# Alternating high-part and low-part products in the wide FFN chunks, and turning the row factors one unit earlier

## The edit

In every unit of a wide chunk the low-part product now follows right behind its high-part product (same bank, same weight tile), where before all eight high-part products came first and all eight low-part ones second. TensorE waits for `lo_done` once, ahead of the unit, instead of for `hi_done` ahead and `lo_done` in the middle. The order of tiles and banks changes too: the banks are innermost in the first three units of each chunk and the row tiles in the last; before, the banks were innermost in chunk 0 and the row tiles in the others. The second chunk waits for all of its other banks at its start, not ahead of the bank that needs it. The turn of the row factors stands ahead of the last unit of chunk 0, where before it stood behind it.

```diff
--- before.py
+++ after.py
@@ -2652,8 +2652,7 @@
             chunk("o1", x_hi, x_lo, ready=first_half("norm2", "o", "o1"))
 
 
-            def wide_chunk(name, i, hidden, chunk_slot, others_free, layer=None, step=None, ready=lambda kt: None,
-                           order=range(4)):
+            def wide_chunk(name, i, hidden, chunk_slot, others_free, layer=None, step=None, ready=lambda kt: None):
 
                 d = CHUNKS.at(chunk_slot, 0, layer)
                 if i == 0:
@@ -2661,27 +2660,25 @@
                     others_free(0)
                 elif i == 1 and step is None:
                     wait(pe, acc_free[(d + 1).slot(2)], (d + 1).lap(2))
+                    others_free(1)
                 else:
                     wait(pe, wide_free, HIDDEN.at(hidden, i - 1, layer, step, 2))
                 banks = [side[:, m, :] for side in wide_sides(chunk_slot, i, layer) for m in range(2)]
                 for unit in range(U):
                     n = UNITS.at(name, i * U + unit, layer, step, 2 * U)
-                    products = ([(q, m) for q in range(UNIT_K) for m in range(4)] if i == 0 else
-                                [(q, m) for m in order for q in range(UNIT_K)])
-                    for q, m in products:
+                    if unit < U - 1:
+                        order = [(q, m) for q in range(UNIT_K) for m in range(4)]
+                    else:
+                        order = [(q, m) for m in range(4) for q in range(UNIT_K)]
+                    for q, m in order:
                         kt = unit * UNIT_K + q
-                        if m == 0 and i == 0:
+                        if m == 0:
                             ready(kt)
-                        if (q, m) == products[0]:
-                            wait(pe, hi_done, n + 1)
-                        if i == 1 and step is None and unit == 0 and q == 0 and m >= 2:
-                            others_free(m)
-                        pe.matmul(banks[m], w_hi[:, n.slot(SPLIT), q, m * P:(m + 1) * P], x2[:, kt, :],
-                                  start=kt == 0, stop=False)
-                    wait(pe, lo_done, n + 1)
-                    for q, m in products:
-                        kt = unit * UNIT_K + q
-                        mm = pe.matmul(banks[m][:, S:], w_lo[:, n.slot(SPLIT), q, m * P:(m + 1) * P], x2[:, kt, 0:S],
+                        if m == 0 and q == 0:
+                            wait(pe, lo_done, n + 1)
+                        cols = slice(m * P, (m + 1) * P)
+                        pe.matmul(banks[m], w_hi[:, n.slot(SPLIT), q, cols], x2[:, kt, :], start=kt == 0, stop=False)
+                        mm = pe.matmul(banks[m][:, S:], w_lo[:, n.slot(SPLIT), q, cols], x2[:, kt, 0:S],
                                        start=False, stop=kt == KD - 1)
                     mm.then_inc(unit_used, 1)
 
@@ -2691,7 +2688,7 @@
                     if side == 0:
                         free(SCORES, score_free, "taps", 0)
                     else:
-                        turn_read(pe, "norm2", 2 + (TURNS.at("norm2", 2).slot(2) + side) % 2)
+                        turns_read(pe, "norm2", 4)
                 wide_chunk("f0", i, "ff", "d0", others_free, None, step, ready)
 
             ff_chunk(0, ready=second_half("norm2", "o"))
@@ -2743,23 +2740,26 @@
             def swiglu(f, layer, first=lambda kt: None, last=lambda kt: None):
 
                 def others_free(side):
-                    if side == 2 + factors_in:
+                    if side == 1:
                         turn_read(pe, f"L{f}_r", 0, layer)
-                    elif side:
                         turn_read(pe, *(norm_turn(layer, 3) if f == "a" else ("Lb_norm", 3, layer)))
                     elif f == "b":
                         free(SCORES, score_free, "Lsum", 3, layer)
                     else:
                         free(SCORES, score_free, "Latt", 0, layer)
 
-                def up_chunk(i, step=None, ready=lambda kt: None, order=range(4)):
-                    wide_chunk(f"L{f}_up0", i, f"L{f}_hid", f"L{f}_up0", others_free, layer, step, ready, order)
-
-                factors_in = TURNS.at(f"L{f}_r", 0, layer).slot(2)
-                up_chunk(0, ready=first)
-                wait(pe, s_r_rows, Count(2 * layer + 1 + int(f == "b")))
-                turned(f"L{f}_r", 0, [r_rows[:, t, :] for t in range(TT)], layer)
-                up_chunk(1, order=(0, 1, 3 - factors_in, 2 + factors_in))
+                def up_chunk(i, step=None, ready=lambda kt: None):
+                    wide_chunk(f"L{f}_up0", i, f"L{f}_hid", f"L{f}_up0", others_free, layer, step, ready)
+
+                def first_and_factors(kt):
+
+                    first(kt)
+                    if kt == KD - UNIT_K:
+                        wait(pe, s_r_rows, Count(2 * layer + 1 + int(f == "b")))
+                        turned(f"L{f}_r", 0, [r_rows[:, t, :] for t in range(TT)], layer)
+
+                up_chunk(0, ready=first_and_factors)
+                up_chunk(1)
                 with pe.Fori(0, (UPS - 3) // 2) as j:
                     for i in (2, 3):
                         up_chunk(i, j)
```

## What the kernel has to compute

```python
h = h + jnp.square(jax.nn.relu(hn @ w_ff1[l])) @ w_ff2[l]          # first block
...
def _swiglu_ffn(x, w_gate_up, w_down):
    g, u = jnp.split(x @ w_gate_up, 2, axis=-1)
    return (jax.nn.silu(g) * u) @ w_down
...
for i in range(DEPTH_2):
    h = h + 0.5 * _swiglu_ffn(_rms_norm(h, ffn1_norm[i]), ffn1_w_gate_up[i], ffn1_w_down[i])
    ...                                                             # mixer
    h = h + 0.5 * _swiglu_ffn(_rms_norm(h, ffn2_norm[i]), ffn2_w_gate_up[i], ffn2_w_down[i])
```

## Where the time went without the edit

| | |
|---|---|
| time, median of 3 | 1401.89 us (1401.8 to 1402.26) |
| profiled execution | 1402.26 us, span 1400.5 us |
| TensorE matmul busy | 1389.4 us (99%), 8156 matmuls |
| VectorE busy | 981.0 us (70%) |
| ScalarE busy | 840.0 us (60%) |
| granted TensorE clock | 0.998 of full speed |
| chain that ended last | PE 99% |
| high-part products of wide chunks | 832 + 448 + 384 = 1664, into `acc`, `pair`, `turns` |
| HBM traffic | 177 GB/s over the span |

### Profiler output for the unedited kernel

How to read it: one execution, slowest core, us unless ns; L and a number is a source line. 1 busy time by engine, 2 the same in 40 slices (tenths; PEclk the granted TensorE clock), 3 DMA queues, 4 the chain that set the end, 5 groups by cost and what they waited for, 6 DMA issues and landing times.

```text
span 1400.5 us, 21697 instructions
## 1 busy us (share of the span) xinstructions
PE 1389.4 (99%) x8156; PEld 1170.0 (84%) x8156; DVE 981.0 (70%) x1319; ACT 840.0 (60%) x1267; POOL 21.2 (2%) x32
## 2 busy tenths in 40 slices
PE   9999999999999999999999999999999999999997
PEld 8777788888888888887888888888888878888886
DVE  5877866775657776568876765677775678777745
ACT  7688756554356554477765554565554677655544
POOL 1100000000000000000000000000000000000000
PEclk9999999999999999999999999999999999999999
DMA  9833565655566665543566665566555424766650
GB/s 318 304 97 105 164 197 167 199 193 192 189 186 208 189 185 195 151 151 103 161 200 192 193 202 191 166 197 191 186 191 161 155 93 145 210 188 193 204 187 31
DMA packets 129581, 249.62 MB, mean 178 GB/s; under 512 B 8488, under 2 KB 11904, under 8 KB 129504
## 3 DMA queue, kind: packets, MB, share of 16 engines
q1 hardware_dynamic: 126912, 240.52, 55.3%
q0 software_dynamic: 2240, 7.73, 1.7%
q10 hardware_dynamic: 352, 0.32, 0.1%
HBM read 247.49 MB, written 1.05 MB: 177 GB/s over the span
## 4 chain that ended last, share of the span: by engine, by line
PE 99%; DVE 0%; ACT 0%; DMA 0%; issue 0%
PE acc L2336 16%; PE acc L2338 16%; PE acc L2337 16%; PE acc L2679 14%; PE pair L2679 7%; PE acc L2684 7%; PE turns L2679 6%; PE pair L2684 4%; PE turns L2684 3%; PE turns L2349 3%; PE pair L2800 2%; PE pair L2378 1%; PE turns L2403 1%; PE turns L2467 0%; PE pair L2410 0%; PE pair L2448 0%
## 5 line engine op out<-in xcount | busy, mean ns | idle before, releaser
L1401 DVE TENSOR_TENSOR w_lo<-stage,w_hi 128x1024 fp32r<-128x1024 f32 (+2 forms) x462 | 550.4, 1200 | 231.2 <-ACT w_hi L737 225.1
L737 ACT ACTIVATE w_hi<-stage 128x1024 fp32r<-128x1024 f32 (+2 forms) x462 | 477.7, 1043 | 306.3 <-PE acc L2338 203.4
L2679 PE MATMUL acc<-x,w_hi 128*128 128x512 f32 x832 | 231.2, 395 | 0.0
L2336 PE MATMUL acc<-w_hi,x_hi 128*128 128x512 f32 (+2 forms) x448 | 176.1, 393 | 0.1
L2338 PE MATMUL acc<-w_hi,x_lo 128*128 128x512 f32 (+2 forms) x448 | 170.0, 380 | 0.0
L2337 PE MATMUL acc<-w_lo,x_hi 128*128 128x512 f32 (+2 forms) x448 | 170.0, 379 | 0.0
L2679 PEld LDWEIGHTS acc<-x,w_hi 128*128 128x128 f32 x832 | 143.1, 190 | 18.7
L2684 PEld LDWEIGHTS acc<-x,w_lo 128*128 128x128 f32 x832 | 128.7, 189 | 16.3
L2336 PE MATMUL acc<-w_hi,g_hi 128*128 128x512 f32 x352 | 137.3, 390 | 0.0
L2337 PE MATMUL acc<-w_lo,g_hi 128*128 128x512 f32 x352 | 137.0, 389 | 0.0
L2338 PE MATMUL acc<-w_hi,g_lo 128*128 128x512 f32 x352 | 137.0, 389 | 0.0
(11 more groups left out here) (382 smaller groups left out, 1766.3 us busy)
## 6 DMA issues: line engine op xcount, KB each, us to landing
stage<-in_ffn_w_gate_up SPq DMA_DIRECT2D x176, 512.0 KB, 3.8
stage<-in_ffn_w_down SPq DMA_DIRECT2D x88, 512.0 KB, 4.4
stage<-in_w_in SPq DMA_DIRECT2D x64, 512.0 KB, 4.4
stage<-in_w_ff SPq DMA_DIRECT2D x64, 512.0 KB, 4.4
stage<-in_w_out SPq DMA_DIRECT2D x16, 512.0 KB, 3.9
stage<-in_w_ple_gate SPq DMA_DIRECT2D x16, 512.0 KB, 4.5
stage<-in_w_lru_up SPq DMA_DIRECT2D x8, 512.0 KB, 3.8
stage<-in_w_o SPq DMA_DIRECT2D x8, 512.0 KB, 4.5
```

The costliest lines, as they stand in the source:

```text
L737: act.activation(w_hi[:, n.slot(SPLIT), 0:t, 0:w], stage[:, n.slot(STAGE), 0:t, 0:w], ACT.Copy).then_inc(hi_done, 1)
L1401: dve.tensor_tensor(w_lo[:, n.slot(SPLIT), 0:t, 0:w], stage[:, n.slot(STAGE), 0:t, 0:w], w_hi[:, n.slot(SPLIT), 0:t, 0:w].bitcast(F32), AL ...
L2336: pe.matmul(dst, xh, wh, start=kt == 0, stop=False)
L2679: pe.matmul(banks[m], w_hi[:, n.slot(SPLIT), q, m * P:(m + 1) * P], x2[:, kt, :], start=kt == 0, stop=False)
```

## A guess before measuring

The prediction took TensorE, busy for 99% of the span, to bound the kernel. It summed 1401.9 - 1 (alternation) + 5.2 (waits for the row factors) to 1406 us, range 1398 to 1428.

## Timing with the edit

The kernel now needs 0.64% more time.

The changed kernel takes 1411.36 us (median of 4, 1409.99 to 1411.69) against 1401.97 us: slower by 9.4 us, a ratio of 1.0064 (95% interval 1.0047 to 1.0083).

A forecast was written before the change was run, and what follows sets the result against it.

The forecast's parts named there:

- the larger term: Turn of the row factors, first FFN of both layers: TensorE waits 2.6 us for the copy, adding 5.2 us in all.
- the wrong sign: Alternating wide and narrow products in the wide chunks was forecast as little change, -1 us.
- The first case: In the 208 units of the wide chunks, the 25 ns cost of going from narrow to wide vanishes, giving back 5.2 us.
- That the low weights are needed earlier costs nothing: Wide chunks: low weights lie ready more than one unit ahead, so waiting for them earlier adds no time.
- The strongest case for the other side: Narrow products, held at 119 ns by instruction issue, become 12 ns shorter when alternated: 20 us back, 1387 us; faster 0.14.

## Review

### Why the prediction was right, and which steps missed

The change made the kernel slower by 9.4 us (ratio 1.0064, interval 1.0047 to 1.0083). The forecast was 1406 us, with 1398 to 1428, and more likely slower than not; 1411.4 us lies inside, 5.4 us above the forecast time. The direction and the larger term were right in their mechanism; the clock was left out and alternation had the wrong sign, so 4 us were forecast where 9.4 were added.

**Main cause: the turn of the row factors was moved ahead of a unit, to where its input is not there yet.** The row factors are the row norm's scale, which VectorE writes and TensorE transposes. The prediction read this from two instants: the last unit of the first chunk starts 2.3 us before the copy that makes the factors, in the first FFN of both layers, and it priced the wait at 2.6 us each, 5.2 us. The trace after shows idle times of 2.28 and 2.26 us, and a delay of 2.6 us in each. With this move alone, and the products grouped as before, the kernel took 1410.43 us, a ratio of 1.0052 (1.0035 to 1.0069): most of the 1.0064. With the turn put back alone, and alternation kept, it took 1404.87 us, 2.8 us above the kernel before in place of 9.4. In the second FFNs, where the factors are ready in time, that kernel lost nothing (123.97 and 123.95 us, before 123.95 and 123.97).

**What this term left out: the clock.** It was sized as the bare wait. With the move alone the granted clock fell from 1.00 to 0.50 (2.4 to 1.2 GHz) at both idle times, for 3.41 us each; in the profiled execution of the full change it fell behind the first only. When 24 transposes filled the idle time, with nearly the same delay, the clock stayed at 1.00 and the kernel took 1408.38 us (ratio 1.0039 in place of 1.0052), so about 2 us of what the move costs are the clock. The one execution of the move alone whose mean granted clock was 0.999, as before the change, took 1407.55 us; the other three, at 0.995 or 0.996, took 1410.21 to 1410.82 us. The Trainium skill, in "TensorE: Matmul & The Clock Gate", section "HAM oscillation — how this bites in real kernels", says that a wait of TensorE between bursts can drop its clock, so that the next burst starts at half speed. By that rule filling the gap should help, and the traces agree, with 0.50 at an idle gap of 2.54 us and 1.00 behind a filled one; behind one idle gap of 2.26 us the clock stayed at 1.00.

**The step that missed: alternation was taken as near to free, -1 us.** The argument was that a return from narrow to wide products costs about 25 ns (its rows differ by 30: 2.76 and 2.79 us a unit), once per unit when grouped. When they alternate that cost would either vanish, 5.2 us back, or come at each of the eight returns, 36 us more; -1 us was a choice between the two and not worked out. The first case is what happened in the first block's FFN: 2.773 us against 2.793, and 0.58 us saved. But in the gated FFNs of the changed kernel's trace a unit takes 2.827 us, and each of the four loses about 1.4 us to it. The prediction had no case in which the same code keeps one of two steady rhythms. The size was off with the sign. With alternation alone the kernel took 1404.65 us, a ratio of 1.0016 (1.0006 to 1.0026): a loss of 2.4 us, not a gain of 1. In its trace two gated FFNs ran fast (123.60 us each) and two slow (125.29 us).

How many FFNs ran slow in the timed executions of the full change was not recorded; these are about 3 us shorter than the profiled one, in which all four did. The new order of banks and row tiles was not run alone; in the first block's FFN alternation took 89.66 us with the old order and with the new one.

**That the slow rhythm does not belong to the gated FFNs is shown.** With alternation kept and eight transposes ahead of the second chunk all four ran at 2.773 us a unit in the trace. In the traces the rhythm changes only where the stream of products is interrupted and entered anew; what in that entry decides is open. Behind eight transposes in a row every trace here shows the fast one; behind two, both occur, even in one execution; behind four, all but one of the entries were slow. The step from pure 512-column products always gave the slow one until the next interruption.

**The other steps.** That the low weights are needed earlier costs nothing: the list of waits after has none for them in a wide chunk. The strongest case for the other side, narrow products held at 119 ns by instruction issue and 12 ns shorter when alternated, fell: they became 117 ns in the fast rhythm of 230 and 117, 2 to 3 ns less, while the wide ones went from 227 to 230. For the isolated step of one matmul the Trainium skill, in "TensorE: Matmul & The Clock Gate", section "Back-to-back issue gap", gives columns / 2.4 + 2.5 ns, which for these two shapes makes an estimate of 216 and 109 ns. The rows here have 227 and 120 ns in long runs of one shape, each some 11 ns more; the measurement decides.

**The parts add up within their intervals.** The ratios of the two parts alone, 1.0052 and 1.0016, make 1.0068; both together measured 1.0064. The third piece, the early wait for all banks of the second chunk, costs nothing in the changed kernel, where the factors were turned one unit earlier. It does cost once the turn stands right ahead of that chunk: TensorE then waits 0.5 to 0.9 us, 2.7 us over four FFNs, for ScalarE's copy of the factors.

### What to carry over

Before moving a small dependent step earlier in a saturated engine's stream, put the instant of its new place beside the instant at which its input is written; here two instants of the trace of before, the unit's start at 417.64 us and the start of the copy that writes its input at 419.96 us, gave the sign and more than half of the size. Then ask how long the engine will stand idle, since the half clock around 2.5 us without work cost about half as much again (1.3 and 1.6 us on 2.7 us). And where a rewrite changes the rhythm of an instruction stream, price it per instruction, measure it in more than one stretch, and read the spread of the timings: steps of a fixed size point at a stream that settles in one of several steady rhythms.

### What the runs showed of the hardware

- Alternating 512-column and 256-column fp32 products, each with its own weight load, settles at one of two paces at full clock: 346.7 ns a pair (230, 117, or 231, 112, 233, 118 over two pairs, which the second chunk onward kept in all four gated FFNs behind eight transposes) and 353.4 ns a pair (241, 120, 235, 114, 232, 118 over three pairs). Each held for 40 units, over 100 us, without a change. Grouped products had one rhythm in all four kernels that group them, 2.793 us a unit.
- The kernels that alternate spread in steps, about 1402.5, 1405 and 1407.2 us with the turn put back, while the kernel with grouped products and eight transposes ahead of the second chunk lay within 1.0 us.
- An idle gap of 2.54 us, behind some 400 us at full clock, was enough for the granted clock to go to half for 3.41 us, twice in the trace; one of the four timed executions of that kernel kept a mean granted clock of 0.999, so it does not always fall. Of two gaps of 2.3 us one did it. Gaps of up to 0.9 us did not.
